# All weight matrices laid out so that each partition reads one run per transfer

## The chip, the cores and the metric

The kernel runs on the 8 cores of one Trainium2 chip, one program on all of them, with different data. Two cores share one of the four batch entries: each computes half of its tokens, one of them with the token order reversed. The metric is the time on the device, in microseconds, of the slowest core. Each core has TensorE (PE), VectorE (DVE), ScalarE (ACT), GpSimd (POOL) and SyncE (SP), and 16 DMA engines that all its transfers run on.

## The reference

One layer over x of 4 x 4096 x 1024, with 256 context tokens per batch entry. D is 1024.

```python
mod = silu(c) @ w_mod + b_mod                    # (B, 6D): shift, scale, gate, twice
h  = modulate(rms_norm(x, g_norm1), sh1, sc1)
hc = modulate(rms_norm(ctx, g_norm1), csh1, csc1)
q, k, v, a, g = split(h @ w_in)                  # w_in 1024 x 2560
k_c, v_c = split(hc @ w_in[:, 512:1536])
y_na = neighbourhood_attention(q, k, v, k_c, v_c)   # 8 heads, 8 x 16 window, bias, all context keys
y_cv = conformer_conv(a, g)                      # a * sigmoid(g), depthwise 31, layer norm, silu
x = x + gt1 * (concat(y_na, y_cv) @ w_out)
h2 = modulate(rms_norm(x, g_norm2), sh2, sc2)
u = depthwise_conv(h2 @ w_up)                    # width 3, w_up 1024 x 5632
x = x + gt2 * ((silu(gate) * val) @ w_down)      # w_down 2816 x 1024
out = rms_norm(x, g_final)
```

## The kernel before

A core handles 16 tiles of 128 own tokens and three of halo (19 x tiles), and two context tiles. One list of steps, ORDER, is made by `schedule()`; every engine walks the same list, carries out what each step asks of it, in order, and waits on semaphores for the others. Nothing is reordered at run time.

**Stages.** The opening computes the first 2048 columns of the modulation (step `modS`, L510) and normalises and transposes x tiles 0 to 3 (`xload`, `norm`, `turn`). Then five groups of x tiles and the context go through the input projection (k, q, a and gate, v; L499 in a helper), and the preparation of each next group is spread between the steps: of group 0's 16 steps, `turn` of x tile 4 stands behind the third, that of tile 5 behind the sixth, and so on. Attention follows, with the other 16 column blocks of the modulation between its steps (`mod`, L521 and L528; `modload`, L1086), then the output projection, then the MLP in six groups of 3 or 4 blocks of 128 hidden columns (`up` L688 and L695, `down` L709; `load`, L1106 to L1110).

**Weights.** They lie in HBM in float32 and in SBUF in bf16. GpSimd issues their loads, which convert on the way; this is the software queue, q0. The contraction dimension of 1024 is cut into 8 pieces (kc) of 128 partitions, so a load of some columns of a matrix [1024, N] has, for each partition, 8 runs, one per kc, N numbers apart in HBM. At the start six such loads are issued back to back: wmS in two pieces (kc 0 to 5 and 6 to 7, 2048 columns), then of w_in the columns of k, q, a with gate, and v. SBUF holds w_in as one tile `win`. Two buffers take the MLP's groups in turn; block i of a group is the column range i*128 to (i+1)*128 of each kc.

**x and constants.** SP issues all of these, on the hardware queue, q1, in the order of its steps: three constants, x tiles 0 to 3 (two buffers; tile i + 2 is issued once tile i is scaled), seven constants at step `modA`, x tiles 4 to 9. Each x tile is 128 rows of 4 KB.

The matmuls of the projection take their weights with the same 128 or 512 columns as before in either form of the tile; a wait on the semaphore of the load (d_ws, d_wk, d_wq, d_wag, d_wv, d_wm, d_upg, d_upv, d_dn) stands ahead of the first use.

Of the kernel before, what the change touches and what calls it, by code (L numbers as in the profile page):

```python
# [231 lines left out]
def build():  # L232
    nc = bass.Bass("TRN2", target_bir_lowering=False)

    def din(name, shape):
        return nc.dram_tensor(name, list(shape), F32, kind="ExternalInput").ap()
# [4 lines left out]
    wmod_d = din("w_mod", [D, 6 * D])  # L241
# [4 lines left out]
    win_d = din("w_in", [D, 2560])  # L246
# [18 lines left out]

    with ExitStack() as top:
# [53 lines left out]
        win = sb(r, "win", [128, 8, 2560], BF16)  # L320
# [44 lines left out]
        wupg[0] = sb(r, "wupg0", [128, 8, GMAX * 128], BF16)  # L365
        wupv[0] = sb(r, "wupv0", [128, 8, GMAX * 128], BF16)
# [124 lines left out]
        def pe():  # L491
# [10 lines left out]
            for step in ORDER:  # L502
# [37 lines left out]
                elif kind == "k":  # L540
# [4 lines left out]
                    project(step, n, lambda kc: win[:, kc, 512 + ch * 128:640 + ch * 128], lambda kc: h[:, kc, 0:n], p_k)  # L545
                elif kind == "q":
# [3 lines left out]
                    project(step, n, lambda kc: win[:, kc, ch * 128:(ch + 1) * 128], lambda kc: h[:, kc, 0:n], p_q)  # L550
                elif kind == "u":
# [4 lines left out]
                    project(("gate", g, ch), n, lambda kc: win[:, kc, 2048 + ch * 128:2176 + ch * 128], lambda kc: h[:, kc, 0:n], p_g)  # L556
                    project(step, n, lambda kc: win[:, kc, 1536 + ch * 128:1664 + ch * 128], lambda kc: h[:, kc, 0:n], p_a)
                elif kind == "v":
# [4 lines left out]
                    project(step, 512, lambda kc: h[:, kc, j * 128:(j + 1) * 128], lambda kc: win[:, kc, 1024:1536], p_v)  # L563
                elif kind == "kc":
                    ch, h = step[1], h_buf(len(GROUPS))
                    q.wait_ge(v_h, NFRONT)
                    project(step, 256, lambda kc: win[:, kc, 512 + ch * 128:640 + ch * 128], lambda kc: h[:, kc, 0:256], p_kc)
                elif kind == "vc":
                    t, h = step[1], h_buf(len(GROUPS))
                    project(step, 512, lambda kc: h[:, kc, t * 128:(t + 1) * 128], lambda kc: win[:, kc, 1024:1536], p_vc)  # L570
# [478 lines left out]
        def pool():  # L1049
# [11 lines left out]
            for i, (k0, k1) in enumerate(((0, 6), (6, 8))):  # L1061
                G.dma_start(out=wmS[:, k0:k1, :], in_=wmod_v[:, k0:k1, 0:2 * D]).then_inc(d_ws[i], 16)
            for n0, n1, landed in ((512, 1024, d_wk), (0, 512, d_wq), (1536, 2560, d_wag), (1024, 1536, d_wv)):
                G.dma_start(out=win[:, :, n0:n1], in_=win_v[:, :, n0:n1]).then_inc(landed, 16)
            q.wait_ge(v_init, 1)
            for step in ORDER:
# [10 lines left out]
                elif kind == "modload":  # L1077
                    k = step[1]
                    b = MODS[k]
# [6 lines left out]
                    G.dma_start(out=wm[k % 2][:], in_=wmod_v[:, :, b * 256:(b + 1) * 256]).then_inc(d_wm[k % 2], 16)  # L1086
                elif kind == "wload":
                    q.wait_ge(a_etab, 8)
                    for i in range(2):
# [184 lines left out]
```

## Time and profile before

| | |
|---|---|
| time, median of 3 runs | 1030.9 us (1029.83 to 1031.59) |
| the profiled execution's own time | 1022.11 us |
| span of its slowest core (core 0) | 1021.0 us |
| spans of the 8 cores | 1009.8 to 1021.0 us |
| mean granted TensorE clock of the cores | 0.961 to 0.970 |
| TensorE busy | 882.9 us, 86% of the span |
| VectorE, ScalarE, GpSimd busy | 706.6, 540.7, 363.1 us |
| DMA | 57029 packets, 80.77 MB moved (as written), 99.38 MB read from HBM |

The profile shows one execution on the slowest core. The profiled execution was faster than the timed runs. A number of MB or GB/s of a queue counts bytes as written; a load that converts float32 to bf16 reads twice as many. The share of a queue is the time of its packets over that of 16 engines; it can pass 100%, since packets overlap a little.

### The profile page before, as it was taken

How to read it: one execution, taken by the hardware profiler on the slowest of the kernel's cores; microseconds unless marked ns; L12 is line 12 of the kernel's file. 1: busy time of each engine (PE TensorE's matmuls, PEld its weight loads, DVE VectorE, ACT ScalarE, POOL GpSimd, SP SyncE). 2: the span in 40 equal slices, each digit the busy share in tenths (PEclk: the TensorE clock that was granted, in tenths of full speed). 3: DMA queues.
4: the chain of work that ended last, by engine and by line, in shares of the span. 5: the costliest groups of instructions: out<-in, count | busy, mean ns of one | idle time of the engine just before them, and what ended most of it. 6: DMA issues, size and time to landing. Idle time of an engine off the chain costs nothing.

```text
span 1021.0 us, 20248 instructions; the slowest of 8 cores (1009.8 to 1021.0 us)
## 1 busy us (share of the span) xinstructions
PE 882.9 (86%) x6884; PEld 501.1 (49%) x6884; DVE 706.6 (69%) x1104; ACT 540.7 (53%) x877; POOL 363.1 (36%) x407
## 2 busy tenths in 40 slices
PE   0289999898748877689998999999999999999984
PEld 0234444345427766664554555555555555555542
DVE  4346575666467788464997877877866866876787
ACT  1022343424567868576665555555555555555664
POOL 3012023022021112100006554664654645554774
PEclk9999999999789989799998999999999999999997
DMA  8996144143278646904415117043017008000223
GB/s 166 174 204 174 42 112 111 45 113 67 64 134 119 74 54 83 136 17 133 142 42 89 26 13 113 1 65 61 1 19 107 1 2 124 2 1 1 83 101 148
DMA packets 57029, 80.77 MB, mean 79 GB/s; under 512 B 4449, under 2 KB 41569, under 8 KB 56930
## 3 DMA queue, kind: packets, MB, share of 16 engines
q0 software_dynamic: 40512, 41.75, 27.9%
q1 hardware_dynamic: 16418, 37.73, 12.3%
q8 instruction: 58, 0.95, 0.4%
q14 instruction: 41, 0.34, 0.1%
HBM read 99.38 MB, written 8.39 MB: 106 GB/s over the span
## 4 chain that ended last, share of the span: by engine, by line
PE 64%; DVE 13%; issue 8%; ACT 7%; DMA 6%; POOL 1%; DVEq 0%; ACTq 0%; another core or an unknown queue 0%; POOLq 0%
PE psbig L688 13%; PE psbig L695 13%; PE psbig L709 13%; PE psbig L499 11%; ACT sb_pT L771 4%; DMA sb_wmS<-w_mod 3%; PE psbig L656 3%; PE psbig L582 3%; PE psbig L614 2%; DMA sb_wm<-w_mod 2%; DVE sb_xm L1042 2%; PE psbig L627 1%; DVE sb_gl L1030 1%; ACT sb_gl L806 1%; DVE sb_pT L969 1%
## 5 line engine op out<-in xcount | busy, mean ns | idle before, releaser
L1118 POOL TENSOR_TENSOR sb_vl<-sb_vl,sb_v 128x410 f32<-128x410 f32 (+3 forms) x114 | 121.6, 1067 | 272.2 <-DVE sb_vl L1036 272.2
L688 PE MATMUL psbig<-sb_h2T,sb_wupg 128*128 128x412 bf16 (+3 forms) x912 | 175.6, 337 | 9.1 <-DVE sb_gl L1033 9.1
L695 PE MATMUL psbig<-sb_h2T,sb_wupv 128*128 128x412 bf16 (+3 forms) x912 | 175.3, 336 | 0.0
L709 PE MATMUL psbig<-sb_wdn,sb_hid 128*128 128x512 bf16 x704 | 167.4, 383 | 4.9 <-POOL sb_hid L1125 3.8
L499 PE MATMUL psbig<-sb_hT,sb_win 128*128 128x512 bf16 (+3 forms) x672 | 134.5, 355 | 12.7 <-DVE sb_hT L885 3.6
L1125 POOL TENSOR_TENSOR sb_hid<-sb_sl,sb_vl 128x410 bf16<-128x410 f32 (+3 forms) x114 | 136.9, 1201 | 24.0 <-POOL sb_vl L1118 23.5
L771 ACT ACTIVATE sb_pT<-psbig 128x896 bf16<-128x896 f32 (+1 forms) x136 | 118.0, 903 | 40.1 <-PE psbig L614 35.3
L806 ACT ACTIVATE sb_gl<-psbig,sb_fcb,sb_fcw 128x410 f32<-128x410 f32 (+3 forms) x114 | 77.0, 676 | 100.8 <-PE psbig L688 100.7
L688 PEld LDWEIGHTS psbig<-sb_h2T,sb_wupg 128*128 128x128 bf16 x912 | 89.0, 99 | 83.7 <-issue 12.4
L695 PEld LDWEIGHTS psbig<-sb_h2T,sb_wupv 128*128 128x128 bf16 x912 | 89.5, 99 | 67.5 <-issue 1.1
L1042 DVE TENSOR_TENSOR sb_xm<-psbig,sb_xm 128x1024 f32<-128x1024 f32 x96 | 116.1, 1215 | 2.3 <-PE psbig L709 1.9
L1030 DVE SCALAR_TENSOR_TENSOR sb_gl<-psbig,sb_fcw,sb_gl 128x410 f32<-128x410 f32 (+3 forms) x114 | 71.6, 628 | 65.7 <-ACT sb_gl L806 65.6
L810 ACT ACTIVATE sb_vl<-psbig,sb_fcb,sb_fcw 128x410 f32<-128x410 f32 (+3 forms) x114 | 77.3, 678 | 64.7 <-PE psbig L695 43.7
L709 PEld LDWEIGHTS psbig<-sb_wdn,sb_hid 128*128 128x128 bf16 x704 | 68.9, 98 | 83.6 <-issue 12.1
L499 PEld LDWEIGHTS psbig<-sb_hT,sb_win 128*128 128x128 bf16 x672 | 60.9, 99 | 79.7 <-issue 24.5
L1036 DVE SCALAR_TENSOR_TENSOR sb_vl<-psbig,sb_fcw,sb_vl 128x410 f32<-128x410 f32 (+3 forms) x114 | 71.5, 627 | 38.1 <-ACT sb_v L812 37.9
L1033 DVE SCALAR_TENSOR_TENSOR sb_gl<-psbig,sb_fcw,sb_gl 128x410 f32<-128x410 f32 (+3 forms) x114 | 71.8, 630 | 11.9
L969 DVE TENSOR_TENSOR sb_pT<-sb_pT,sb_Etab 128x640 bf16<-128x640 bf16 (+3 forms) x152 | 63.7, 444 | 15.0 <-ACT sb_pT L771 13.6
L814 ACT ACTIVATE sb_sl<-sb_gl 128x410 f32<-128x410 f32 (+3 forms) x114 | 60.6, 531 | 21.1 <-DVE sb_gl L1033 21.0
L1072 POOL TENSOR_SCALAR sb_rst<-sb_ssq 128x1 f32<-128x1 f32 x21 | 10.7, 511 | 162.4 <-ACT sb_xn L725 161.4
L812 ACT ACTIVATE sb_v<-psbig,sb_fcw 128x410 f32<-128x410 f32 (+3 forms) x114 | 66.4, 582 | 0.0
L627 PE MATMUL psbig<-sb_vaug,sb_pT 128*128 128x65 bf16 x664 | 45.0, 199 | 15.6 <-DVE sb_pT L969 12.3
(133 smaller groups left out, 1169.1 us busy)
## 6 DMA issues: line engine op xcount, KB each, us to landing
sb_xt<-x SPq DMA_DIRECT2D x19, 512.0 KB, 4.6
sb_wm<-w_mod POOLq DMA_DIRECT2D x16, 512.0 KB, 7.6
sb_xr<-x SPq DMA_DIRECT2D x16, 512.0 KB, 4.0
out<-sb_xm SPq DMA_DIRECT2D x16, 512.0 KB, 2.7
sb_wupg<-w_up POOLq DMA_DIRECT2D x4, 1024.0 KB, 11.7
sb_wupv<-w_up POOLq DMA_DIRECT2D x4, 1024.0 KB, 17.5
sb_wdn<-w_down POOLq DMA_DIRECT2D x4, 1024.0 KB, 21.5
sb_bst<-btab SPq DMA_DIRECT2D x8, 448.0 KB, 5.0
```

Source lines behind the costliest of these rows:

```text
L499: mm = T.matmul(ps[:, 0:n], lhs(kc), rhs(kc), start=(kc == 0), stop=(kc == 7))
L688: mm = T.matmul(PS[bg][:, 0:no + 2], wupg[s][:, kc, i * 128:(i + 1) * 128], h2T[:, kc, o0:o0 + no + 2], start=(kc == 0), stop=(kc == 7))
L695: mm = T.matmul(PS[bg + 1][:, 0:no + 2], wupv[s][:, kc, i * 128:(i + 1) * 128], h2T[:, kc, o0:o0 + no + 2], start=(kc == 0), stop=(kc == 7))
L709: mm = T.matmul(PS[b0 + half][:, :], hid[:, i, t * 128:(t + 1) * 128], wdn[s][:, i, half * 512:(half + 1) * 512], start=(i == 0), stop=(i ...
L771: A.activation(pT[n % 4][:, 0:w // 128, :].rearrange("p a b -> p (a b)"), PSBIG[:, b0 * 512:b0 * 512 + w], AF.Exp).then_inc(a_ex, 1)
L806: A.activation(gl[k][:, 0:no], PS[2 * k][:, 1:1 + no], AF.Identity, bias=fcb[:, j:j + 1], scale=fcw[:, j, 1:2]).then_inc(a_gl, 1)
L810: A.activation(vl[k][:, 0:no], PS[2 * k + 1][:, 1:1 + no], AF.Identity, bias=fcb[:, NFC + j:NFC + j + 1], scale=fcw[:, NFC + j, 1:2]).then ...
L969: op = V.tensor_tensor(pT[n % 4][:, j:j + m, :], pT[n % 4][:, j:j + m, :], Etab[:, n % 8, t0:t0 + m, :], ALU.mult)
L1030: V.scalar_tensor_tensor(gl[k][:, 0:no], PS[2 * k][:, 0:no], fcw[:, j, 0:1], gl[k][:, 0:no], ALU.mult, ALU.add).then_inc(v_g1, 1)
L1042: V.tensor_tensor(xm[:, t, :], PSBIG[:, b0:b0 + 1024], xm[:, t, :], ALU.add).then_inc(v_dn, 1)
L1118: G.tensor_tensor(vl[k][:, 0:no], vl[k][:, 0:no], v2[k][:, 0:no], ALU.add).then_inc(g_va, 1)
L1125: G.tensor_tensor(hid[:, i, o0:o0 + no], sl[k][:, 0:no], vl[k][:, 0:no], ALU.mult).then_inc(g_hid, 1)
```

## The change

On the host, each weight matrix is rearranged once more, so that all that one transfer brings to a partition lies in one run in HBM: [128, 8, n] for w_in's parts and for the first modulation columns, [128, 16, 8, 256] for the other modulation blocks, [128, 44, 8, 128] for w_up, [128, 22, 1024] for w_down. In SBUF `win` becomes four tiles, and the MLP's up tiles put the block ahead of kc, so that the destination is one run too. The values loaded, the number and order of the transfers, the waits and all compute instructions are the same.

```diff
-    wmod_d = din("w_mod", [D, 6 * D])
+    wmS_d = din("w_mod_first", [128, 8, 2 * D])
+    wm_d = din("w_mod_rest", [128, 16, 8, 256])
...
-    win_d = din("w_in", [D, 2560])
+    wk_d = din("w_in_k", [128, 8, 512])
+    wq_d = din("w_in_q", [128, 8, 512])
+    wv_d = din("w_in_v", [128, 8, 512])
+    wag_d = din("w_in_ag", [128, 8, 1024])
...
-    wout_d = din("w_out", [D, D])
-    wup_d = din("w_up", [D, 2 * DFF])
+    wout_d = din("w_out", [128, 8, D])
+    wup_d = din("w_up", [128, 44, 8, 128])
...
-    wdn_d = din("w_down", [DFF, D])
+    wdn_d = din("w_down", [128, NFC, D])
...
-        wupg[0] = sb(r, "wupg0", [128, 8, GMAX * 128], BF16)
+        wupg[0] = sb(r, "wupg0", [128, GMAX, 8, 128], BF16)
...
-                        mm = T.matmul(PS[bg][:, 0:no + 2], wupg[s][:, kc, i * 128:(i + 1) * 128],
+                        mm = T.matmul(PS[bg][:, 0:no + 2], wupg[s][:, i, kc, :],
...
-                G.dma_start(out=wmS[:, k0:k1, :], in_=wmod_v[:, k0:k1, 0:2 * D]).then_inc(d_ws[i], 16)
-            for n0, n1, landed in ((512, 1024, d_wk), (0, 512, d_wq), (1536, 2560, d_wag), (1024, 1536, d_wv)):
-                G.dma_start(out=win[:, :, n0:n1], in_=win_v[:, :, n0:n1]).then_inc(landed, 16)
+                G.dma_start(out=wmS[:, k0:k1, :], in_=wmS_d[:, k0:k1, :]).then_inc(d_ws[i], 16)
+            for dst, src, landed in ((wk, wk_d, d_wk), (wq, wq_d, d_wq), (wag, wag_d, d_wag), (wv, wv_d, d_wv)):
+                G.dma_start(out=dst[:], in_=src).then_inc(landed, 16)
...
-                    G.dma_start(out=wm[k % 2][:], in_=wmod_v[:, :, b * 256:(b + 1) * 256]).then_inc(d_wm[k % 2], 16)
+                    G.dma_start(out=wm[k % 2][:], in_=wm_d[:, k, :, :]).then_inc(d_wm[k % 2], 16)
...
-                    G.dma_start(out=wupg[s][:, :, 0:n * 128], in_=wup_v[:, :, j0 * 128:(j0 + n) * 128]).then_inc(d_upg[s], 16)
+                    G.dma_start(out=wupg[s][:, 0:n, :, :], in_=wup_d[:, j0:j0 + n, :, :]).then_inc(d_upg[s], 16)
...
+def _rows(w, n):
+    return np.ascontiguousarray(w.reshape(n, 128, -1).transpose(1, 0, 2), np.float32)
```

The transfers of the opening on GpSimd's queue, before (the numbers behind a name are partitions and the runs and numbers that each reads):

```order
L1059 DMA sb_ident<-ident 128x128
L1060 DMA sb_id_54<-ident 128x32
L1062 DMA sb_wmS<-w_mod 128x6x2048
L1062 DMA sb_wmS<-w_mod 128x2x2048
L1064 DMA sb_win<-w_in 128x8x512 x2
L1064 DMA sb_win<-w_in 128x8x1024
L1064 DMA sb_win<-w_in 128x8x512
```

The same place in the changed kernel:

```order
L1061 DMA sb_ident<-ident 128x128
L1062 DMA sb_id_54<-ident 128x32
L1064 DMA sb_wmS<-w_mod_first 128x12288
L1064 DMA sb_wmS<-w_mod_first 128x4096
L1066 DMA sb_wk<-w_in_k 128x4096
L1066 DMA sb_wq<-w_in_q 128x4096
L1066 DMA sb_wag<-w_in_ag 128x8192
L1066 DMA sb_wv<-w_in_v 128x4096
```

No transfer has moved; each now names one run per partition.

## Rows read from the trace of the kernel before

**Rows 1.** Waits of PE, whole span: who waited for whom, us, times, longest us.
```profile
PE psbig L510 <- DMA sb_wmS<-w_mod: 36.2, 2, 32.8
PE psbig L499 <- DMA sb_win<-w_in: 2.6, 1, 2.6
PE psbig L528 <- DMA sb_wm<-w_mod: 2.7, 1, 2.7
```

**Rows 2.** Windows view: length, PE, PEld, DVE, ACT, POOL, clock, DMA share, GB/s.
```profile
700.00:800.00 100.00, 100.00 (x535) 52.24 (x534) 72.96 (x96) 55.13 (x96) 56.22 (x51) 0.99 0.22 32
```

**Rows 3.** The page: DMA queues; packets, MB, share of 16 engines.
```profile
q0 software_dynamic: 40512, 41.75, 27.9%
q8 instruction: 58, 0.95, 0.4%
```

**Rows 4.** DMA view, 28 to 38 us: packets, MB, share of 16 engines.
```profile
q0 software_dynamic: 456, 1.61, 99.1%
q1 hardware_dynamic: 454, 0.07, 7.4%
```

**Rows 5.** DMA view, 44 to 48 us.
```profile
q0 software_dynamic: 635, 0.63, 117.3%
```

**Rows 6.** DMA view, 8.5 to 16 us.
```profile
q0 software_dynamic: 280, 1.15, 98.7%
```

**Rows 7.** DMA view, 18 to 26 us.
```profile
q0 software_dynamic: 223, 0.91, 71.0%
q1 hardware_dynamic: 222, 0.84, 31.3%
```

**Rows 8.** Timeline of DMA issues of POOL and SP: start us, us, instruction, count.
```profile
2.86 1.56 POOL L1062 DMA_DIRECT2D sb_wmS<-w_mod  x2
...
2.44 12.95 SPq L1148 DMA_DIRECT2D sb_xt<-x  x4
44.84 36.46 SPq L1148 DMA_DIRECT2D sb_xt<-x  x6
```

**Rows 9.** DMA view, 0 to 45 us: issues, KB each, median us to landing.
```profile
sb_wmS<-w_mod POOLq DMA_DIRECT2D x1, 1024.0 KB, 35.1
sb_win<-w_in POOLq DMA_DIRECT2D x1, 2048.0 KB, 66.7
sb_xt<-x SPq DMA_DIRECT2D x5, 512.0 KB, 8.2
sb_fcb<-fcbT SPq DMA_DIRECT2D x1, 22.0 KB, 25.1
```

**Rows 10.** Timeline around the modulation waits: POOL's issue, then PE.
```profile
403.94 0.92 POOL L1086 DMA_DIRECT2D sb_wm<-w_mod  x1 [2.75 <-PE psbig L528]
...
411.14 0.69 PE L614 MATMUL psbig<-sb_qB,sb_kT 128*128 128x128 bf16 x5 [4.43 <-issue]
425.61 0.54 PE L528 MATMUL psbig<-sb_ccb,sb_wm 128*128 128x2 bf16 x16 [2.67 <-DMA sb_wm<-w_mod]
```

**Rows 11.** DMA view, 397 to 426 us.
```profile
q0 software_dynamic: 5429, 3.85, 101.3%
```

**Rows 12.** DMA view, 5 to 8.5 us.
```profile
q0 software_dynamic: 144, 0.01, 6.2%
```

**Rows 13.** Timeline of ACT, then DVE, while x tile 4 is scaled.
```profile
53.23 1.06 ACT L725 ACTIVATE sb_xn<-sb_xt 128x1024 bf16<-128x1024 f32 x1 [8.66 <-DMA sb_xt<-x]
...
55.60 0.75 DVE L872 TENSOR_SCALAR sb_xn<-sb_xt,sb_rst 128x1024 bf16<-128x1024 f32 x1 [2.75 <-POOL sb_rst L1074]
```

**Rows 14.** Timeline of PE in projection group 0.
```profile
53.10 7.92 PE L499 MATMUL psbig<-sb_hT,sb_win 128*128 128x512 bf16 x24 [2.91 <-DVE sb_hT L885]
60.86 0.61 PE L538 MATMUL psbig<-sb_ident,sb_xn 128*128 128x128 bf16 x8
61.30 5.34 PE L499 MATMUL psbig<-sb_hT,sb_win 128*128 128x512 bf16 x24
```

**Rows 15.** DMA view, 623 to 629 us.
```profile
q0 software_dynamic: 720, 1.22, 110.7%
```

More of the change, by code:

```diff
@@ L319, in build @@
         M_END = (r.cur + 31) // 32 * 32
-        win = sb(r, "win", [128, 8, 2560], BF16)
+        wk = sb(r, "wk", [128, 8, 512], BF16)
+        wq = sb(r, "wq", [128, 8, 512], BF16)
+        wv = sb(r, "wv", [128, 8, 512], BF16)
+        wag = sb(r, "wag", [128, 8, 1024], BF16)
         WIN_END = r.cur
@@ L544, in pe @@
                     q.wait_ge(d_wk, 16)
-                    project(step, n, lambda kc: win[:, kc, 512 + ch * 128:640 + ch * 128], lambda kc: h[:, kc, 0:n], p_k)
+                    project(step, n, lambda kc: wk[:, kc, ch * 128:(ch + 1) * 128], lambda kc: h[:, kc, 0:n], p_k)
                 elif kind == "q":
@@ L549, in pe @@
                     q.wait_ge(d_wq, 16)
-                    project(step, n, lambda kc: win[:, kc, ch * 128:(ch + 1) * 128], lambda kc: h[:, kc, 0:n], p_q)
+                    project(step, n, lambda kc: wq[:, kc, ch * 128:(ch + 1) * 128], lambda kc: h[:, kc, 0:n], p_q)
                 elif kind == "u":
@@ L555, in pe @@
                     q.wait_ge(d_wag, 16)
-                    project(("gate", g, ch), n, lambda kc: win[:, kc, 2048 + ch * 128:2176 + ch * 128], lambda kc: h[:, kc, 0:n], p_g)
-                    project(step, n, lambda kc: win[:, kc, 1536 + ch * 128:1664 + ch * 128], lambda kc: h[:, kc, 0:n], p_a)
+                    project(("gate", g, ch), n, lambda kc: wag[:, kc, 512 + ch * 128:640 + ch * 128], lambda kc: h[:, kc, 0:n], p_g)
+                    project(step, n, lambda kc: wag[:, kc, ch * 128:(ch + 1) * 128], lambda kc: h[:, kc, 0:n], p_a)
                 elif kind == "v":
@@ L562, in pe @@
                     q.wait_ge(d_wv, 16)
-                    project(step, 512, lambda kc: h[:, kc, j * 128:(j + 1) * 128], lambda kc: win[:, kc, 1024:1536], p_v)
+                    project(step, 512, lambda kc: h[:, kc, j * 128:(j + 1) * 128], lambda kc: wv[:, kc, :], p_v)
                 elif kind == "kc":
@@ L566, in pe @@
                     q.wait_ge(v_h, NFRONT)
-                    project(step, 256, lambda kc: win[:, kc, 512 + ch * 128:640 + ch * 128], lambda kc: h[:, kc, 0:256], p_kc)
+                    project(step, 256, lambda kc: wk[:, kc, ch * 128:(ch + 1) * 128], lambda kc: h[:, kc, 0:256], p_kc)
                 elif kind == "vc":
                     t, h = step[1], h_buf(len(GROUPS))
-                    project(step, 512, lambda kc: h[:, kc, t * 128:(t + 1) * 128], lambda kc: win[:, kc, 1024:1536], p_vc)
+                    project(step, 512, lambda kc: h[:, kc, t * 128:(t + 1) * 128], lambda kc: wv[:, kc, :], p_vc)
                 elif kind == "conv":
@@ L1228, in make_in_maps @@
     shared = {
-        "w_mod": np.ascontiguousarray(w_mod[0], f), "bmodT": _colT(b_mod[0], 48),
+        "w_mod_first": _rows(w_mod[0][:, 0:2 * D], 8), "w_mod_rest": np.ascontiguousarray(
+            _rows(w_mod[0], 8).reshape(128, 8, 24, 256)[:, :, list(MODS)].transpose(0, 2, 1, 3)), "bmodT": _colT(b_mod[0], 48),
         "bmodG": np.ascontiguousarray(np.concatenate([b_mod[0][2 * D:3 * D], b_mod[0][5 * D:6 * D]]), f),
         "g1T": _colT(g_norm1[0], 8), "g2T": _colT(g_norm2[0], 8),
-        "w_in": np.ascontiguousarray(w_in[0], f), "cbT": _colT(conv_b[0], 4),
+        "w_in_q": _rows(w_in[0][:, 0:512], 8), "w_in_k": _rows(w_in[0][:, 512:1024], 8), "w_in_v": _rows(w_in[0][:, 1024:1536], 8),
+        "w_in_ag": _rows(w_in[0][:, 1536:2560], 8), "cbT": _colT(conv_b[0], 4),
         "lngT": _colT(ln_g[0], 4), "lnbT": _colT(ln_b[0], 4),
-        "w_out": np.ascontiguousarray(w_out[0], f), "w_up": np.ascontiguousarray(w_up[0], f),
-        "fcbT": _colT(ffn_conv_b[0], 44), "w_down": np.ascontiguousarray(w_down[0], f),
+        "w_out": _rows(w_out[0], 8), "w_up": np.ascontiguousarray(_rows(w_up[0], 8).reshape(128, 8, 44, 128).transpose(0, 2, 1, 3)),
+        "fcbT": _colT(ffn_conv_b[0], 44), "w_down": _rows(w_down[0], NFC),
         "g_final": np.ascontiguousarray(g_final, f), "ident": ident,
```

19 lines of the change are left out of this document (7 added, 12 removed).

## The prediction

> **What bounds the kernel now.** I read the waits of TensorE first. Of a span of 1021.0 us it stands idle before three kinds of work because weights have not landed: 36.2 us ahead of the first modulation matmuls, 2.6 us once ahead of the input projection, and 2.7 us once ahead of a later modulation step [rows 1]. In a stretch of the MLP it is busy 100.00 of 100 us [rows 2], and in the whole list it never waits for a weight of the MLP, so those loads are hidden. A change in how weights are loaded can therefore give at most about 41 us, nearly all of it in the first 40 us, and the question is what those 40 us and what follows are made of.
>
> The totals by queue come next. The weights run on the software queue (q0, issued by GpSimd, which casts float32 to bf16 on the way): 40512 packets for 41.75 MB, about 1 KB each as written, twice that as read [rows 3]. Everything of SyncE (tiles of x, constants) runs on q1. An engine can also serve a much longer packet: the instruction queue q8 moves 0.95 MB in 58 packets, 16 KB each, in 0.4% of 16 x 1021 us, so 1.1 us apiece.
>
> Then the same view, cut to stretches of the opening. From 28 to 38 us q0 alone fills 99.1% of the 16 engines: 1.61 MB written, 3.22 MB read in 10 us, 322 GB/s [rows 4]. With 1 KB packets, from 44 to 48 us, it is 0.63 MB written in 4 us, 315 GB/s read [rows 5]. So the read rate hardly depends on the packet: 75 us of engine time for 635 packets are 118 ns per 1 KB, and from 8.5 to 16 us 118 us for 280 packets are 423 ns per 4 KB [rows 6]; four short ones cost 472. That is some 16 ns per packet, 4% of a 4 KB one. The opening is bound by bytes.
>
> **How the two queues share.** This decides the case. From 18 to 26 us both queues have work: 223 packets of q0 and 222 of q1. From 28 to 38 us: 456 and 454, although those of q0 hold 3.5 KB on average and those of q1 154 bytes [rows 4, 7]. The engines take one packet of each queue in turn, whatever its size. q0's packets of the first pair last 0.71 x 128 / 223 = 0.41 us, q1's 0.18 us. The Trainium skill ("DMA: Bandwidth & Descriptors", section "Queues, rings and completion order") says that an engine goes round between the queues at packet granularity; by that rule, the trace agrees.
>
> **The change, part by part.** No instruction is added, removed or moved: the same DMAs, matmuls and waits in the same order. Matmuls read the same number of columns from SBUF; the stationary 128 x 128 blocks stay 128 columns in a row, so I cost TensorE's side at nothing. GpSimd issues two loads, of 768 and 256 runs, in 1.56 us [rows 8], and nothing waits for it there, so nothing is won either. The bytes stay the same.
>
> What changes is the run. Where a partition read 6 runs of 2048 numbers it reads one of 12288 (24 KB written, 48 KB read), then 8 KB (the second piece, w_in's q, k and v), 16 KB (a and gate), 4 KB for a modulation block in place of 512 bytes, 6 to 8 KB for MLP weights in place of 0.75 to 2 KB. The program names each as one run, and 16 KB packets exist [rows 3], so I expect one packet per partition. Each engine serves 8 partitions. For the six opening loads it then has 6 x 8 = 48 packets on q0, where it had 64 + 4 x 64 = 320.
>
> Gain, bytes faster: 4% on 320 GB/s, so 330. Gain, the 2.6 us before the projection: a and gate land 66.7 us after issue now [rows 9]; they come earlier. Gain, the 2.7 us at 425 us: there the modulation block issued at 403.94 sits behind the first MLP load [rows 10]. q0 moves 3.85 MB in 5429 packets from 397 to 426 us, 709 bytes each [rows 11]; without 16 ns on most of them, 16 engines save about 5 us, so the whole wait goes. Sum of the gains: 5.3 us.
>
> Loss, the tiles of x. The order on q1 is fixed: x tiles 2 and 3 (8 packets per engine each and a semaphore write), seven constants (63 small packets), then x tile 4, issued at 44.84 [rows 8]. So 81 packets of q1 stand ahead of tile 4. Each needs a turn, and as long as q0 has work it gives at most 48 turns, the first 4 before q1 has any: 48 KB at 330 / 16 = 20.6 GB/s are 2.4 us, so the fourth begins at 15.7 us, and tile 2 is issued near 14 us (SyncE's four issues end at 15.4). Tile 4 thus cannot land before q0 is empty. When is that? 18.87 MB read (9.44 MB written: 4 of w_mod, 5 of w_in) at 330 GB/s is 57.2 us; in 44 turns q1 gets 16 rows of x at 0.18 us and 28 small ones at 0.026 us (7.4% of 160 us over 454, rows 4), 3.6 us. q0 starts at 8.5 us, when its packets turn from 0.01 MB in 3.5 us to full load [rows 6, 12]. 8.5 + 57.2 + 3.6 = 69.3 us. The rest of the constants takes 0.8 us, tile 4 itself 8 x 0.18 = 1.4, landing 0.7: 72.2. The same arithmetic on the kernel before puts the second piece of w_mod at 8.5 + 25.4 + 16 x 0.18 + about 50 x 0.026 = 38.1 us, against 3.6 + 35.1 = 38.7 measured.
>
> From the square of tile 4 on ScalarE (53.23) to the end of its scaling on VectorE are 3.1 us [rows 13], so its transpose on TensorE can start near 75.3 us. It starts at 60.86 now [rows 14]. TensorE's queue is in order: behind that transpose stand all other projections of group 0, and nothing can fill the gap. Loss: 14.4 us. An earlier first projection (w_mod lands some 2 us sooner) only lengthens the wait. After a gap TensorE runs the first 24 projection matmuls in 7.92 us, the next 24 in 5.34 [rows 14]; the second gap buys this again: 2.6 us. From there each group hangs on the one before it, with TensorE the releaser, so I let the shift run through to the end. What is late next is tile 6, issued once tile 4 is scaled; it has 56 matmuls, over 13 us, to land behind, and a tile lands 8.2 us after its issue even in the loaded opening [rows 9].
>
> Sum: 14.4 + 2.6 - 2.6 - 2.7 = 11.7 us. The profiled execution took 1022.1 us, so 1033.8. The runs shown have a median of 1030.9, 8.8 us over it; the forecast is 1030.9 + 11.7, rounded **1043 us**.
>
> **Bounds of what isn't shown.** No row has a read run of 48 KB. Slowest near row: 1.15 MB in 7.5 us, 307 GB/s [rows 6], 4.3 us more. Fastest: a quiet load in the MLP, 1.22 MB written in 6 us, 407 GB/s [rows 15], 46.4 us in place of 57.2, 10.8 less. I take 330, near the rows of the same stage, where all eight cores load at once. The Trainium skill ("HBM Reference", section "Specifications (TRN2)") gives a core about 358 GB/s when both cores of a pair stream. This case's opening shows 315 to 322. At the page's figure, as an estimate, q0 would be empty 4.5 us sooner and the loss 10 instead of 14.4. A second unknown is TensorE's own instruction fetch: in the load at 411.14 it stood 4.43 us for no visible reason [rows 10]. Waiting behind packets of 12 KB read (0.6 us) instead of 1.5 KB could double that, or the shorter load could remove it; I put it at nothing and keep 4.4 either way.
>
> **Rivals.**
> 1. *Runs are cut short.* If a casting run is cut into packets of 2048 numbers (4 KB written), the opening keeps its turns: 16 + 16 + 32 + 16 packets per engine for w_in, enough for the constants. 176 packets less per engine at 16 ns are 2.8 us, which removes the 2.6 us, and the 2.7 us goes too: 5.3 faster, 1025.6. For: no q0 packet in this case is known to hold more numbers than 2048. Against: 16 KB packets exist on another queue. The skill's page "DMA: Bandwidth & Descriptors" ("SDMA does more than copy") gives 2048 as the most elements of the unit that computes in flight; if casts obey it, this is the case. No run here shows it yet.
> 2. *Long packets, but q1 is not held up*: an engine may go on with the other queue within a long packet. Tile 4 lands as before; w_mod lands about 2 us earlier, since fewer packets cost 4%: 7 faster, 1024. Against: the one-to-one counts.
> 3. *The straight reads run at the quiet rate of 407 GB/s*. Then q0 is empty at 58.5, the transpose starts near 64.5, a loss of 3.6; with 2.6 lost and 5.3 won it is 0.9 us slower, 1032: no difference. It decides from about 400 GB/s on.
> 4. *Hidden anyway or not done*: 1031.
>
> **Chances.** Forecast 0.63 (own range 1036 to 1052); rival 1 0.14; rival 2 0.11; rival 3 0.07; rival 4 0.05. The low end takes in rivals 1, 3 and 4 and half of rival 2: 1025. The high end is 307 GB/s and a doubled fetch stall, 1043 + 4.3 + 4.4, and something for loads further on: 1055. A measurement of this kernel tells about 0.2% from no change; by that bound faster is 0.26, same 0.09, slower 0.65.
>
> **What would show it.** Right: q0 with about 8000 packets in place of 40512; equal counts of q0 and q1 from 18 us on, q1 with few; the constant fcb landing over 45 us after issue in place of 25.1; a wait of ScalarE or TensorE for x tile 4 until about 72 us; TensorE idle from about 59 to 75 us; no wait for weights near 70 and 425 us; the MLP unchanged. Wrong: 4 KB packets on q0 (rival 1), or long ones with tile 4 landing by 55 us (rival 2).

## The result and the profile after

The changed kernel is slower: its time over that of the kernel before, run on the same chip, is 1.0099 (95% interval 1.0070 to 1.0128), 10.2 us on the 1030.4 us that the kernel before took there. It had been forecast at 1043 us, 11.7 above the median shown. In some executions of every kernel here the cores of one die have a clearly lower granted clock and take some per cent longer; all ratios leave those out, which for the changed kernel leaves two executions, 1040.2 and 1040.6 us.

The profiled execution of the changed kernel took 1040.16 us, 18.0 more than the one of before. Core 0 took 8.9 us more (1029.9 for 1021.0); the slowest core is now core 6. On the mean of the cores 6.7 us of the difference lie in the MLP: its cores 4 to 7 spent 504 us there, at a lower granted clock (core 6 below), where before they spent 490 to 492; cores 0 to 3 spent 496 both times. On another chip all cores took 490 to 492 us there, with the new layout (kernel 4 below) as with the old (kernel 2). I therefore compare stage by stage on all cores, and judge times by the ratios.

From the page of the changed kernel:

```profile
PE 888.6 (86%) x6812; PEld 506.4 (49%) x6884; DVE 705.8 (68%) x1104; ACT 541.4 (52%) x877; POOL 349.3 (34%) x407
...
q0 software_dynamic: 8256, 41.75, 23.1%
q1 hardware_dynamic: 16418, 37.73, 11.9%
```

The same 41.75 MB on the software queue are now 8256 packets in place of 40512, and the engines spend 23.1% of the span on them in place of 27.9% [rows 3]. So the change did what it says, and by the totals it looks like a gain. The waits of TensorE on core 0 tell otherwise (who waited for whom: us, times, longest us):

```profile
PE psbig L512 <- DMA sb_wmS<-w_mod_first: 36.7, 2, 30.5
PE psbig L540 <- DVE sb_xn L874: 15.5, 1, 15.5
...
PE psbig L530 <- DMA sb_wm<-w_mod_rest: 2.9, 1, 2.9
```

The wait for the first modulation columns is as long as before (36.7 for 36.2), the one for a and gate is gone, that for a later modulation block has stayed on this core [rows 1]. New among the long ones is a single wait of 15.5 us at L540, the transpose of an x tile. TensorE's timeline shows which one (start, length, what, idle before and its releaser):

```profile
30.48 2.70 PE L512 MATMUL psbig<-sb_ccb,sb_wmS 128*128 128x2 bf16 x96 [30.48 <-DMA sb_wmS<-w_mod_first]
39.39 0.99 PE L512 MATMUL psbig<-sb_ccb,sb_wmS 128*128 128x2 bf16 x32 [6.21 <-DMA sb_wmS<-w_mod_first]
...
53.97 6.63 PE L501 MATMUL psbig<-sb_hT,sb_wk 128*128 128x512 bf16 x23 [3.29 <-DVE sb_hT L887]
76.13 1.01 PE L540 MATMUL psbig<-sb_ident,sb_xn 128*128 128x128 bf16 x8 [15.53 <-DVE sb_xn L874]
76.94 3.62 PE L501 MATMUL psbig<-sb_hT,sb_wk 128*128 128x512 bf16 x8
80.35 3.88 PE L501 MATMUL psbig<-sb_hT,sb_wq 128*128 128x512 bf16 x15
...
87.97 3.62 PE L501 MATMUL psbig<-sb_hT,sb_wag 128*128 128x512 bf16 x16
```

After the first 24 projections comes the turn of x tile 4. It starts at 76.13 us; before, at 60.86 with no wait [rows 14]. VectorE is only the last link: it scales the tile, ScalarE squares it first, and ScalarE's row names the origin:

```profile
72.76 1.06 ACT L727 ACTIVATE sb_xn<-sb_xt 128x1024 bf16<-128x1024 f32 x1 [27.69 <-DMA sb_xt<-x]
```

x tile 4 has landed at 72.76 us where before the square began at 53.23 [rows 13]. It was issued at 45.34, half a microsecond later than before [rows 8], so it was under way for 27 us. What it waited for stands in the view of the DMA queues, 40 to 56 us (packets, MB, share of 16 engines); first before, then after:

```profile
q0 software_dynamic: 1911, 2.03, 90.4%
q1 hardware_dynamic: 603, 1.13, 23.0%
```

```profile
q0 software_dynamic: 301, 2.79, 103.5%
q1 hardware_dynamic: 297, 0.08, 3.7%
```

301 packets of one queue, 297 of the other. Before, q1 had caught up by then and moved 1.13 MB, x tiles among them; after, it moves one small piece of a constant for each long piece of weights, 0.08 MB in 16 us, while x tile 4 stands behind them.

Stage by stage, from the records of all cores, mean of the eight, in us. The turns of tiles 4 and 7 are the starts of their transposes' weight loads. Attention runs from ScalarE's first exponential to the first weight load of the output projection's main loop (L656; L658 in the changed kernel), and the output projection from there to the first `up` of the MLP:

| | last modS matmul | turn of tile 4 | turn of tile 7 | attention starts | attention takes | output projection takes |
|---|---|---|---|---|---|---|
| before | 40.0 | 60.7 | 87.4 | 295.1 | 164.8 | 62.2 |
| after | 39.5 | 76.3 | 101.9 | 309.0 | 160.9 | 62.2 |

15.6 us are lost by tile 4's turn, 13.9 are left where attention starts, attention gives 3.9 back, the output projection nothing: 10.0 without the MLP, against 10.2 by the ratio.

### The profile page after: what moved, and what is told of

Its sections match the earlier page's. It is cut to its first block, busy times and chain, and to the rows that moved or that the text cites. A ratio compares the mean times of both kernels' runs of the same rounds, so it can differ in the third digit from the quotient of the medians.

```text
span 1039.0 us, 20176 instructions; the slowest of 8 cores (1025.0 to 1039.0 us)
## 1 busy us (share of the span) xinstructions
PE 888.6 (86%) x6812; PEld 506.4 (49%) x6884; DVE 705.8 (68%) x1104; ACT 541.4 (52%) x877; POOL 349.3 (34%) x407
## 3 DMA queue, kind: packets, MB, share of 16 engines
q0 software_dynamic: 8256, 41.75, 23.1%
## 4 chain that ended last, share of the span: by engine, by line
PE 64%; DVE 12%; DMA 8%; issue 7%; ACT 7%; POOL 1%; DVEq 0%; ACTq 0%; POOLq 0%; SPq 0%
PE psbig L697 13%; PE psbig L690 13%; PE psbig L711 13%; PE psbig L501 11%; ACT sb_pT L773 4%; DMA sb_wmS<-w_mod_first 3%; PE psbig L658 3%; PE psbig L584 3%; PE psbig L616 3%; DMA sb_xt<-x 3%; DMA sb_wm<-w_mod_rest 2%; DVE sb_xm L1044 2%; PE psbig L629 1%; DVE sb_gl L1032 1%; ACT sb_gl L808 1%
## 5 line engine op out<-in xcount | busy, mean ns | idle before, releaser
L690 PE MATMUL psbig<-sb_h2T,sb_wupg 128*128 128x412 bf16 (+3 forms) x912 | 179.1, 342 | 8.4 <-DVE sb_gl L1035 8.4
L697 PE MATMUL psbig<-sb_h2T,sb_wupv 128*128 128x412 bf16 (+3 forms) x912 | 178.5, 341 | 0.0
L711 PE MATMUL psbig<-sb_wdn,sb_hid 128*128 128x512 bf16 x663 | 163.3, 388 | 7.7 <-POOL sb_hid L1126 3.0
L690 PEld LDWEIGHTS psbig<-sb_h2T,sb_wupg 128*128 128x128 bf16 x912 | 90.3, 101 | 85.2 <-issue 13.9
L697 PEld LDWEIGHTS psbig<-sb_h2T,sb_wupv 128*128 128x128 bf16 x912 | 90.8, 101 | 69.3 <-issue 0.7
L711 PEld LDWEIGHTS psbig<-sb_wdn,sb_hid 128*128 128x128 bf16 x704 | 69.7, 100 | 85.8 <-issue 18.6
L971 DVE TENSOR_TENSOR sb_pT<-sb_pT,sb_Etab 128x640 bf16<-128x640 bf16 (+3 forms) x152 | 63.9, 444 | 14.4 <-ACT sb_pT L773 12.9
L501 PE MATMUL psbig<-sb_hT,sb_wag 128*128 128x512 bf16 (+1 forms) x314 | 61.0, 346 | 5.8 <-ACT sb_vaug L751 3.4
L658 PE MATMUL psbig<-sb_wout,sb_yT 128*128 128x512 bf16 x248 | 56.8, 379 | 0.5 <-issue 0.2
L629 PE MATMUL psbig<-sb_vaug,sb_pT 128*128 128x65 bf16 x664 | 45.4, 200 | 12.2 <-DVE sb_pT L971 10.2
```

Of the source, the lines that this page charges most:

```text
L501: mm = T.matmul(ps[:, 0:n], lhs(kc), rhs(kc), start=(kc == 0), stop=(kc == 7))
L658: mm = T.matmul(PS[b0 + half][:, :], yT[:, kc, t * 128:(t + 1) * 128], wout[:, kc, half * 512:(half + 1) * 512], start=(kc == 0), stop=(kc ...
L690: mm = T.matmul(PS[bg][:, 0:no + 2], wupg[s][:, i, kc, :], h2T[:, kc, o0:o0 + no + 2], start=(kc == 0), stop=(kc == 7))
L697: mm = T.matmul(PS[bg + 1][:, 0:no + 2], wupv[s][:, i, kc, :], h2T[:, kc, o0:o0 + no + 2], start=(kc == 0), stop=(kc == 7))
L711: mm = T.matmul(PS[b0 + half][:, :], hid[:, i, t * 128:(t + 1) * 128], wdn[s][:, i, half * 512:(half + 1) * 512], start=(i == 0), stop=(i ...
```

## The experiments

Ten more kernels, in three sessions on three other chips; each is compared with the kernel before in its own session (1017.3 us for kernels 1 to 4, 1019.9 for 5 to 8, 1018.9 for 9 to 11). "us" is the ratio's distance from 1 times that.

| kernel | w_mod's first columns | w_in | constants | later loads | ratio to before | us |
|---|---|---|---|---|---|---|
| after | long | long | early | long | 1.0099 [1.0070, 1.0128] | +10.2 |
| 1 | short | short | early | long | 0.9972 [0.9959, 0.9985] | -2.8 |
| 2 | long | long | early | short | 1.0137 [1.0122, 1.0152] | +13.9 |
| 3 | 4 KB | 4 KB | early | long | 0.9992 [0.9981, 1.0003] | -0.8 |
| 4 | long | long | late | long | 1.0021 [1.0011, 1.0030] | +2.1 |
| 5 | long | short | early | long | 0.9967 [0.9955, 0.9980] | -3.4 |
| 6 | short | long | early | long | 1.0091 [1.0077, 1.0105] | +9.3 |
| 7, 11 | short | short | late | long | 0.9927 [0.9911, 0.9942], 0.9926 [0.9911, 0.9940] | -7.5, -7.5 |
| 8 | short | short | early | only mod blocks long | 0.9958 [0.9944, 0.9971] | -4.3 |
| 9 | long | short | late | long | 0.9923 [0.9907, 0.9939] | -7.8 |
| 10 | short | short | late | short | 0.9963 [0.9950, 0.9976] | -3.8 |

Short is the layout before (packets of 4 KB for w_mod's first columns, 1 and 2 KB for w_in), long the changed one; late constants are issued behind x tile 7. Kernel 11 is kernel 7 once more.

### 1 and 2: the opening apart from the rest

```diff
-                G.dma_start(out=wmS[:, k0:k1, :], in_=wmS_d[:, k0:k1, :]).then_inc(d_ws[i], 16)
+                G.dma_start(out=wmS[:, k0:k1, :], in_=wmod_v[:, k0:k1, 0:2 * D]).then_inc(d_ws[i], 16)
...
-                G.dma_start(out=dst[:], in_=src).then_inc(landed, 16)
+                G.dma_start(out=dst[:], in_=win_v[:, :, n0:n1]).then_inc(landed, 16)
```

That is kernel 1, the changed kernel with its six opening loads as before. Kernel 2 is the complement: the opening's loads changed, all others as before.

> Only the loads behind the opening (w_mod's other blocks, w_out, w_up, w_down) have the new layout; the six opening loads read short runs from the old matrices. Theory (turns: the engines take one packet of each queue in turn, so long packets of q0 starve q1 in the opening): the transpose of x tile 4 starts near 61 us as before, projection group 0 ends near 95 us, and only the attention stage gains, 0 to 5 us by core: 1025 to 1030 us where the kernel before has 1030.5. Rival (the loss sits in the later stages, where one die ran the MLP 13 us slower with a lower granted clock): slower than before by some 5 to 10 us.

> Only the six opening loads have the new layout, all later ones the old. Theory (turns): tile 4's transpose near 76 us, group 0 ends near 110 us, 15 us late, nothing is given back later: 1041 to 1046 us. Rival (later loads cause the loss): no slower than before by more than 0.3%.

Kernel 1 is 2.8 us faster, kernel 2 13.9 us slower, together +11.1 against the +10.2 of the whole change. Both fell inside what was expected. Tile 4's turn on core 0, first in kernel 1 (61.2 on the mean of the cores, 60.7 before), then in kernel 2:

```profile
63.06 0.61 PE L539 MATMUL psbig<-sb_ident,sb_xn 128*128 128x128 bf16 x8
```

```profile
77.52 1.01 PE L543 MATMUL psbig<-sb_ident,sb_xn 128*128 128x128 bf16 x8 [17.98 <-DVE sb_xn L877]
```

So all of the loss is in the opening, and the later loads bring a small gain.

### 3: the same bytes from the same places, in 4 KB packets

The source of the opening's loads has 8 unused numbers after every 2048, so a run ends there; everything else is the changed kernel.

```diff
-    wk_d = din("w_in_k", [128, 8, 512])
+    wk_d = din("w_in_k", [128, 2, 2056])
...
-                G.dma_start(out=dst[:], in_=src).then_inc(landed, 16)
+                n = dst.shape[2] // 512 * 2
+                G.dma_start(out=dst[:].rearrange("p (a b) n -> p a (b n)", a=n), in_=src[:, :, 0:2048]).then_inc(landed, 16)
```

> The changed kernel, but the opening's matrices in HBM have 8 unused numbers behind every 2048, so that a partition's run is cut every 8 KB read: same bytes, same places in HBM to 0.4%, packets of 4 KB written instead of 8, 16 and 24 KB. Theory (turns): q1 gets its turns back, tile 4's transpose starts near 61 us, the 2.6 us wait for a and gate is gone: group 0 ends near 92 us, 1022 to 1028 us. Rival (reading each partition from its own distant long row is what is slow, or spreads the 16 engines apart): as slow as the changed kernel, 1038 to 1043.

```profile
41.41 0.99 PE L512 MATMUL psbig<-sb_ccb,sb_wmS 128*128 128x2 bf16 x32 [4.81 <-DMA sb_wmS<-w_mod_first]
...
64.55 0.61 PE L540 MATMUL psbig<-sb_ident,sb_xn 128*128 128x128 bf16 x8 [1.95 <-DVE sb_xn L874]
```

Its queues from 40 to 56 us:

```profile
q0 software_dynamic: 620, 2.40, 86.2%
q1 hardware_dynamic: 617, 0.42, 13.6%
```

With 4 KB packets q1 has 617 turns in place of 297 (still one for one), and tile 4's turn is at 64.55 in place of 76.13 us. This takes the place in HBM (but for the 32 bytes of padding) and the layout in SBUF out of the question: it is the length of a packet. But the 3 to 8 us of gain were not there, only 0.8, which its interval does not tell from none. One part is the wait that is left, 1.95 us. Another is w_mod: the last modulation matmul starts at 42.0 us on the mean of the cores, 40.0 before and 40.6 in kernel 1, with packets of the same 4 KB; why it is late stays open. And fewer packets save less than thought: from 40 to 72 us this kernel brings 4.51 MB on q0 and kernel 1, with short packets in w_in, 4.35 (sums of the queue view for both), 0.16 MB or about 1 us.

### 4: the constants out of the way

```diff
                     S.dma_start(out=xt[i % 2][:], in_=src).then_inc(d_xt[i % 2], 16)
-                elif kind == "modA":
-                    for dst, src in ((cwT, cw_d), (cbT, cb_d), (lngT, lng_d), (lnbT, lnb_d), (g2T, g2T_d), (fcw, fcw_d), (fcb, fcb_d)):
+                    for dst, src in () if i != 7 else ((cwT, cw_d), (cbT, cb_d), (lngT, lng_d), (lnbT, lnb_d), (g2T, g2T_d), (fcw, fcw_d), (fcb, fcb_d)):
```

The changed kernel, with the 63 small packets per engine issued behind x tile 7.

> The changed kernel with the seven constants issued on q1 behind x tile 7 instead of ahead of tile 4, so 18 packets of q1 and not 81 stand ahead of tile 4 on each engine. Theory (turns): tile 4 lands near 59 us, tile 5 near 69 us, the transpose of tile 5 becomes the late one, 6 us behind; group 0 ends 3 to 5 us later than before instead of 15: 1027 to 1032 us. Rival (bandwidth: q1's bytes wait because q0 takes the engines' time, not turns): the constants are only 0.2 MB, so tile 4 lands less than 2 us earlier than in the changed kernel, 1038 to 1042.

```profile
68.15 1.01 PE L540 MATMUL psbig<-sb_ident,sb_xn 128*128 128x128 bf16 x8 [6.93 <-DVE sb_xn L874]
76.75 0.61 PE L540 MATMUL psbig<-sb_ident,sb_xn 128*128 128x128 bf16 x8 [1.20 <-DVE sb_xn L874]
```

```profile
q0 software_dynamic: 291, 2.61, 96.9%
q1 hardware_dynamic: 91, 0.31, 7.0%
```

The second fence is 40 to 56 us again. Tile 4 now has no constants ahead of it on q1, and its turn comes 8 us earlier than in the changed kernel on core 0, 9.8 on the mean of the cores; at tile 5's turn 8.2 are left, where attention starts 7.5, and the time is 8 us shorter. The path was not quite the one expected: tile 4 was to land near 59 us and tile 5 to be the late one, by 6 us, but tile 4 still waits 6.93 us and tile 5 1.20, and the ratio, times the 1030.5 us that the expectation took for before, gives 1032.7, just above its 1032. That each of tile 4's own eight rows per engine has to let a packet of 8 or 16 KB pass is the likely reason; no run separates it. That 8 of 10 us of loss go by moving less than 0.2 MB of constants is the direct proof that it is a matter of turns, not of bytes.

### 5 and 6: the opening in two halves

Kernel 5 has only w_in's four loads back in the old layout, kernel 6 only w_mod's two. If turns decide, the halves don't add up.

> The changed kernel, with the four loads of w_in as in the kernel before (eight 1 KB or 2 KB packets per partition); w_mod's first columns (24 KB and 8 KB packets) and all later loads stay changed. Theory of turns: w_mod gives queue q1 only 16 turns per engine, so some 65 of its packets are still ahead of x tile 4 at 38 us, but w_in's 256 short packets give a turn every 0.13 us, so they are gone by about 47 us and tile 4 lands in time. Tile 4's transpose stands at 60 to 62 us as before, with no wait over 1 us. Time like the kernel whose opening alone was undone (2.8 us faster than before), give or take 2: 1012.5 to 1016.5 where before is 1017.3. Rival, long reads as such are slow and each part of the opening pays by its bytes: w_mod is 4/9 of them, so 4/9 of 14 us, 6 less the 3 won later: 1020 or more.

> The changed kernel, with the two loads of w_mod's first columns as in the kernel before (8 packets of 4 KB per partition); w_in (8 and 16 KB packets) and all later loads stay changed. Theory of turns: the 64 packets of w_mod per engine let all but 17 to 25 of the 81 small packets through; those and the 8 rows of tile 4 then take turns with w_in's 32 long packets, of 0.8 us (8 KB) and 1.6 us (16 KB). Tile 4 lands at 60 to 67 us, its transpose at 64 to 70, in place of 60.9 (before) and 76 to 77 (all long). Time +1 to +5 us on before: 1018 to 1022 where before is 1017.3. So the two halves of the opening would cost about 0 and 6 us alone and 14 together. Rival, bytes: 5/9 of 14 us less 3 is +5, and with the other half it adds up to the whole.

Tile 4's turn and the queues from 40 to 56 us, in kernel 5:

```profile
62.16 0.61 PE L538 MATMUL psbig<-sb_ident,sb_xn 128*128 128x128 bf16 x8
```

```profile
q0 software_dynamic: 1829, 1.89, 85.4%
q1 hardware_dynamic: 1115, 1.12, 26.7%
```

and in kernel 6:

```profile
79.34 1.01 PE L541 MATMUL psbig<-sb_ident,sb_xn 128*128 128x128 bf16 x8 [16.91 <-DVE sb_xn L875]
```

```profile
q0 software_dynamic: 321, 2.70, 100.8%
q1 hardware_dynamic: 321, 0.03, 3.0%
...
q0 software_dynamic: 232, 2.36, 86.4%
q1 hardware_dynamic: 330, 0.43, 9.8%
```

(the last two are 56 to 72 us).

Kernel 5 is as forecast: 24 KB packets of w_mod delay the constants, but then w_in's short ones give 1115 turns in 16 us, all catch up, and nothing is lost (-3.4 us, about as kernel 1). Kernel 6 was expected at +1 to +5 and is +9.3, tile 4's turn at 78.0 on the mean of the cores in place of 64 to 70. My count of what q1 still had ahead of tile 4 at 40 us was too low. Counted by the queues' view it is 34 packets per engine: 321 from 40 to 56 us, and from 56 to 72 us 330 of which 0.43 MB or 105 are rows of x, so (321 + 225) / 16. w_in has 32 long packets per engine. So in this kernel too tile 4 gets its first turns only as q0 runs dry.

The test by adding up does not come out as I had meant it. Relative to kernel 1 the halves are -0.6 and +12.1 us, 11.5 in sum, and both together +13.0; each figure is uncertain by some 1.5, so the halves add up within the noise. What tells turns from bytes is how the loss is split: the rival by bytes wanted both halves to cost (+3 and +5 us on before), and one costs nothing and the other nearly everything.

### 7 and 11: the best from both

> The kernel with the opening's loads undone and all later loads changed (2.8 us faster than before), and the seven constants issued behind x tile 7 instead of ahead of x tile 4. Theory: 63 small packets per engine at 0.026 us no longer stand between those of w_mod, so w_mod lands 1 to 2 us sooner, and x tile 4 is no longer behind them. Time 0.5 to 2 us below that kernel: 1012 to 1014 where before is 1017.3. Rival: the step that first needs the constants (the convolution's diagonal weights) now waits, or tile 5 and 6 come no sooner: same or slower, 1014.5 to 1017.

> The kernel with the old opening, late constants and all later loads changed, once more, on the chip of the other two: 0.9927 of before on its first chip. Theory: 6 to 8 us faster here too, and no slower than either of the other two by over 1 us. Rival: its first ratio owed something to the chip, and it is 3 to 5 us faster as the one without late constants.

Old opening, constants late, later loads long: 7.5 us faster than before, in two sessions. That is more than the 3 to 5 expected of kernel 7. Where it comes from beside kernel 1, by the means over the cores: w_mod 0.5 us sooner, tile 4's turn 0.2 sooner (61.0), tile 7's 2.3 (85.8 in place of 88.1), attention's start 2.3. So most of it is not w_mod's landing, as I had thought, but the stretch between the turns of tiles 4 and 7: there TensorE waits 2.3 us for a and gate in kernel 1 and 0.8 in kernel 7, on the mean of the cores. That those weights land sooner because the constants no longer take engine time and turns ahead of them is the likely reason.

### 8 and 10: what gains

> The kernel before with one load form changed: the 16 later modulation blocks (512 bytes per packet before, 4 KB now). It tells which of the later loads brings the 4 us in attention. Theory: these blocks are short of time behind the first MLP load; 64 packets of 512 bytes per engine become 8, and attention takes 161 us in place of 165, time 2 to 3 us faster: 1014 to 1015.5 where before is 1017.3. Rival: the gain comes from the first MLP load (96 packets of 1 KB per engine and load, behind which a block waits) or the output projection's weights: then this kernel is within 1 us of before.

> The kernel before with the seven constants issued behind x tile 7 and nothing else changed. Theory: late constants bring 2 to 3 us by themselves (w_mod lands 1 us sooner, tiles 5 to 7 are turned sooner), and add to the 4 us of the changed modulation blocks: 2 to 3.5 us faster than before. Rival: the two gains are one (both only move how a later wait falls), and this kernel is within 1 us of before.

Kernel 8 is the kernel before with one load changed:

```diff
-                    G.dma_start(out=wm[k % 2][:], in_=wmod_v[:, :, b * 256:(b + 1) * 256]).then_inc(d_wm[k % 2], 16)
+                    G.dma_start(out=wm[k % 2][:], in_=wm_d[:, k, :, :]).then_inc(d_wm[k % 2], 16)
```

It is 4.3 us faster where 2 to 3 were expected, at least as much as all later loads together in kernel 1 (2.8; the intervals overlap), and its attention takes 161.5 us. Kernel 10, with the old blocks, takes 164.5 there, before 164.8, and the changed kernel and the eight others with new blocks (1, 3 to 7, 9, 11) 160.5 to 161.6. So the gain is that of the 16 modulation blocks, 512-byte packets before and 4 KB after; the long runs of w_out, w_up and w_down bring nothing that was measured. One execution does not fit fully: kernel 2, whose blocks are old and whose opening is late, takes 162.2 us. By it, 2.6 of the 3.9 us that attention gives back in the changed kernel would have come without the new blocks. The two queue views of attention, on core 0, before and in kernel 8:

```profile
q0 software_dynamic: 20176, 12.85, 61.2%
```

```profile
q0 software_dynamic: 5840, 12.85, 51.4%
```

How fewer packets help there is only partly seen. The wait for a modulation block after the first MLP load is still 3.0 us in kernel 8. One candidate is a number of short stops of TensorE within a group of five matmuls that wait for nothing. Two of before, each 2 us behind the issue of a block (the first row is GpSimd's):

```profile
337.96 0.87 POOL L1086 DMA_DIRECT2D sb_wm<-w_mod  x1 [5.87 <-PE psbig L521]
...
339.71 0.27 PE L627 MATMUL psbig<-sb_vaug,sb_pT 128*128 128x65 bf16 x3 [1.11 <-issue]
348.11 0.34 PE L614 MATMUL psbig<-sb_qT,sb_kT 128*128 128x128 bf16 x3 [1.06 <-issue]
```

and the only one of kernel 8 in the same stretch of attention (310 to 370 us; before has four there, 4.2 us):

```profile
326.29 0.26 PE L628 MATMUL psbig<-sb_vaug,sb_pT 128*128 128x65 bf16 x3 [1.70 <-issue]
```

But kernel 10, with the same 512-byte blocks as before, has in that stretch of core 0 only this one:

```profile
326.48 0.34 PE L614 MATMUL psbig<-sb_qB,sb_kT 128*128 128x128 bf16 x3 [0.26 <-issue]
```

So the stops of one core's stretch come and go with the execution. Over the whole of attention, on the mean of the cores, they are 6.7 us before, 7.3 in kernel 10 and 5.4 in kernel 2 (old blocks), 5.0 in kernel 8 and 6.0 after (new blocks); the waits for a modulation block 2.4, 2.0 and 2.2 against 1.5 and 0.9; those for VectorE 15.0, 14.6 and 14.8 against 13.0 and 13.9. The gain is spread over these. Whether the stops are TensorE's instructions coming late behind the many packets of a block was not tested and stays open.

Kernel 10 shows that the late constants bring 3.8 us by themselves (2 to 3.5 were expected). 3.8 and 4.3 make 8.1, and kernel 7 has 7.5: within their intervals the two gains add up.

### 9: w_mod long, w_in short, constants late

> The changed kernel with w_in's four loads as before (short packets) and the seven constants issued behind x tile 7: the best arrangement by the theory of turns, since w_mod's 24 KB packets are interrupted by few packets of q1 and w_in's short ones give x tile 4 its turns. Measured so far, each against before on its own chip: w_in short alone 3.4 us faster, the old opening with late constants 7.5 us faster. Theory: w_mod lands 0.5 to 1 us sooner than in the latter, tile 4's transpose at 60 to 61 us; 7 to 9 us faster than before. Rival: only the late constants matter and long packets of w_mod cost x tiles 2 and 3 their turns, so that it falls behind the old opening with late constants: 5 to 7 faster.

```profile
30.32 2.70 PE L510 MATMUL psbig<-sb_ccb,sb_wmS 128*128 128x2 bf16 x96 [30.32 <-DMA sb_wmS<-w_mod_first]
39.30 0.99 PE L510 MATMUL psbig<-sb_ccb,sb_wmS 128*128 128x2 bf16 x32 [6.28 <-DMA sb_wmS<-w_mod_first]
```

7.8 us faster, within the noise of kernel 7's 7.5. w_mod's first piece is in 2.4 us sooner than in kernel 7 (30.32 for 32.69) and the second no sooner (39.30 for 39.10; on the mean of the cores 39.4 for 40.2, and 39.7 in kernel 11). A long run for w_mod moves its first piece forward and leaves the end of the stage nearly where it was. Both kernels beat before by 0.7 to 0.8% and, by the ratios, the changed kernel by 1.7%.

## Why the prediction held, and where not

The forecast was +11.7 us, the result +10.2, and the loss comes by the mechanism named. Some steps missed, and part of the nearness is luck. Step by step:

- **One packet each in turn, whatever its length.** Right: 301 and 297 packets from 40 to 56 us, of 9.3 KB and 0.27 KB on average. The Trainium skill ("DMA: Bandwidth & Descriptors", section "Queues, rings and completion order") has each engine go round its queues a packet at a time; the trace agrees, and here packets of 8 to 24 KB, as the profile counts them, took one turn each.
- **Tile 4 lands when q0 is empty, 72.2 us; its turn at 75.3.** 72.76 and 76.13 on core 0. Loss 15.6 on the mean of the cores at that point, 14.4 in the sum. q0 was to be empty at 69.3 us, and its packets do run out there: 28 of them from 68 to 70 us, one from 70 to 72.

```profile
q1 hardware_dynamic: 482, 0.21, 53.1%
q0 software_dynamic: 28, 0.11, 30.6%
```

- **w_mod about 2 us sooner.** Missed. The first piece is, by 2.3 us (30.48 for 32.8 on core 0), but the second, which ends the stage, is in at 39.39, on the mean of the cores only 0.5 us sooner than before. The rate was put at 330 GB/s in place of 320. From 8 to 24 us q0 brings 2.53 MB (316 GB/s read) where it brought 2.13 before; from 24 to 40 us it falls back, 2.09 MB for 2.34, while q1 brings 0.92 MB for 0.47, the x tiles that had been held up among them. The error cost nothing in the sum, since an early w_mod was given no value. Rival 1's price was too high as well: kernel 3, whose opening packets are as rival 1 has them, is 0.8 us faster, not 5.3.
- **The constants.** The landing of fcb was to come over 45 us after its issue, from an issue near 18.6 us. It landed 43.8 after an issue at 27.77, at 71.6. The moment is right, the issue was not: x tile 3's issue itself was held up, and I had left SyncE's times as before.

```profile
2.44 22.00 SPq L1149 DMA_DIRECT2D sb_xt<-x  x4
24.49 0.50 SPq L1152 DMA_DIRECT2D sb_cwT<-cw  x1
```

   SyncE's four issues of x end at 24.4 in place of 15.4 us [rows 8]. Tile 3's buffer came free only when tile 1 had landed (ScalarE begins on it at 20.98 us), itself held up between 24 KB packets, and been scaled.

```profile
20.98 1.06 ACT L727 ACTIVATE sb_xn<-sb_xt 128x1024 bf16<-128x1024 f32 x1 [10.88 <-DMA sb_xt<-x]
```

- **The second slow start, +2.6 us.** The 23 projections behind the gap (one of 24 is missing from the trace) take 3.62 + 3.88 = 7.5 us, 24 of them 5.34 in before [rows 14]: 2.2 us as they stand, so right within 0.4.
- **The 2.6 us wait for a and gate goes.** Right: the row at 87.97 has no wait. Between tile 4's turn and tile 7's the loss shrinks by 1.1 us.
- **The shift runs through to attention.** 13.9 us of 15.6 do.
- **The 2.7 us wait at 425 goes.** Missed on core 0, where the wait is 2.94 us in the changed kernel; half right over all cores: the mean goes from 2.4 to 0.9 us, and three cores have none. The first row is the stop of the next item.

```profile
420.05 0.69 PE L616 MATMUL psbig<-sb_qB,sb_kT 128*128 128x128 bf16 x5 [4.17 <-issue]
434.24 0.54 PE L530 MATMUL psbig<-sb_ccb,sb_wm 128*128 128x2 bf16 x16 [2.94 <-DMA sb_wm<-w_mod_rest]
```

   The reason given failed too: the load ahead of that block was to be 5 us shorter. From the issue of its last part, w_down, to the landing it takes 23.5 us, 22.9 before, on core 0:

```profile
sb_wdn<-w_down POOLq DMA_DIRECT2D x1, 768.0 KB, 22.9
sb_wdn<-w_down POOLq DMA_DIRECT2D x1, 768.0 KB, 23.5
```

   From 406 to 436 us q0 moves 3.93 MB in 863 packets at 82.3% of the engines; before, 3.85 MB in 5429 at 101.3% in 29 us [rows 11]. The engines are less busy and the load is not shorter. In place of these 2.7 us attention as a whole gave 3.9, a gain that I had not seen and that kernel 8 puts down to the modulation blocks, with the reservation of kernel 2. The sum is near by that exchange, which is luck.
- **The instruction stop of 4.43 us in the load**, put at nothing: 4.17 us.
- **The MLP unchanged.** Right for the layout: kernels 1 (new) and 2 (old) take 490.3 and 490.9 us from its start to the end. The window on core 6, whose granted clock is 0.95 here where rows 2 have 0.99 on core 0, is no part of it (last: clock, DMA share, GB/s):

```profile
700.00:800.00 100.00, 99.54 (x509) 51.57 (x515) 69.56 (x91) 53.73 (x93) 52.92 (x50) 0.95 0.25 48
```

Of the rivals, 1 (runs cut at 2048 numbers) is refuted by the packets: from 9 to 16 us q0 has 37 of them with 0.91 MB, 24.6 KB each. The Trainium skill ("DMA: Bandwidth & Descriptors", section "SDMA does more than copy") names 2048 elements as the maximum of the unit that computes in flight; a cast from float32 to bf16 is not bound by it here. Rival 2 (q1 not held up) is refuted by kernels 2 and 4, rival 3 (the quiet read rate) by the 316 GB/s, and rival 4 (no difference) by the ratio's interval.

## What to carry to other kernels

Longer packets are not free when another queue shares the engines: count the packets of the other queue that stand ahead of the next thing needed, and the turns that the long transfer gives while it lasts. If the second number is the smaller, cut the long transfer, or move small rows that nobody needs yet behind it; here the latter alone was worth 3.8 us in the kernel before and 8 us in the changed one. And fewer packets shorten a transfer only where packets, not bytes, fill its time: the 512-byte blocks gained, and for packets of 0.75 KB and more no run shows a gain clear of noise.

## What the runs showed of the hardware

- Packet length hardly moves the read rate with all cores loading: 322 GB/s in packets of 3.5 KB on average before [rows 4], 315 in 1 KB ones [rows 5], 316 in 24 KB ones (8 to 24 us).
- A loss by turns does not follow the bytes: w_mod's first columns are 4/9 of the opening's bytes and cost -0.6 us, w_in is 5/9 and costs +12.1 (from -3.4 and +9.3 against -2.8, each uncertain by some 1.5).
- GpSimd's issue of a modulation block takes 0.53 us with one run per partition, 0.87 with eight:

```profile
357.86 0.53 POOL L1087 DMA_DIRECT2D sb_wm<-w_mod_rest  x1 [5.84 <-PE psbig L523]
```
